# A streaming encoder layer: another loader for the weights, another layout of the bias, and new due times

**Trace summary.** The page is one execution under the profiler, slowest core; times in us unless marked ns, Lnnn a source line. Parts: engine busy times, 40 slices in busy tenths (PEclk is TensorE's granted clock), DMA queues, the critical chain, the costliest instruction groups (busy, mean ns, idle before and its releaser), DMA issues.

```text
span 997.8 us, 31969 instructions; the slowest of 8 cores (985.9 to 997.8 us)
## 1 busy us (share of the span) xinstructions
PE 893.2 (90%) x11880; PEld 624.7 (63%) x11880; DVE 666.7 (67%) x1265; ACT 576.9 (58%) x1155; POOL 278.2 (28%) x431
## 2 busy tenths in 40 slices
PE   1676989999499999999999999999999999999772
PEld 1554765766377666677767767667676766665441
DVE  2477867677276777767777767768676776677442
ACT  3244546666266656666666665756566667656432
POOL 2435412323022222222222222222122222222122
PEclk9788999999799999999999999999999999999887
DMA  9779926775856666756766675665767676556951
GB/s 272 250 245 303 241 52 137 126 138 114 132 115 100 119 145 107 122 114 110 124 114 111 115 126 118 122 118 123 126 119 122 124 119 125 131 122 94 151 98 54
DMA packets 272106, 134.65 MB, mean 135 GB/s; under 512 B 253264, under 2 KB 257744, under 8 KB 268752
## 3 DMA queue, kind: packets, MB, share of 16 engines
q1 hardware_dynamic: 265184, 119.94, 60.9%
q0 software_dynamic: 5904, 6.36, 5.0%
q10 hardware_dynamic: 864, 6.29, 1.9%
HBM read 57.61 MB, written 19.94 MB: 78 GB/s over the span
## 4 chain that ended last, share of the span: by engine, by line
PE 65%; DMA 15%; DVE 7%; issue 4%; SPq 3%; ACT 3%; POOL 1%; DVEq 0%; ACTq 0%; POOLq 0%
PE bk L570 26%; PE bk L664 10%; PE bk L565 7%; DMA PT<-Pe 7%; PE bk L651 5%; PE bk L654 4%; PE scores L601 3%; PE pv L631 3%; DMA late<-rel 3%; PE scores L608 3%; PE bk L674 2%; DMA KC<-wa 2%; SPq L1173 2%; DMA late<-late 1%; DVE nm L953 1%
## 5 line engine op out<-in xcount | busy, mean ns | idle before, releaser
L570 PE MATMUL bk<-xsT,Win 128*128 128x128 bf16 x6336 | 387.6, 222 | 16.9 <-DVE xsT L867 8.4
L570 PEld LDWEIGHTS bk<-xsT,Win 128*128 128x128 bf16 x6336 | 364.9, 99 | 26.7 <-issue 20.0
L786 ACT ACTIVATE Pe<-scores,nm 128x640 bf16<-128x640 f32 (+5 forms) x264 | 197.6, 753 | 105.0 <-DVE nm L953 104.2
L953 DVE TENSOR_REDUCE nm<-scores 128x1 f32<-128x640 f32 (+5 forms) x264 | 193.8, 772 | 55.8 <-PE scores L608 42.6
L664 PE MATMUL bk<-Wg,late 128*128 128x512 bf16 x528 | 130.2, 391 | 12.9 <-DMA late<-late 11.6
L565 PE MATMUL bk<-Win,xsT 128*128 128x512 bf16 x528 | 124.2, 383 | 3.0 <-ACT Win L709 1.6
L1092 POOL TENSOR_TENSOR xr<-xr,gt 128x512 f32<-128x512 f32 x66 | 84.5, 1281 | 116.2 <-DVE gt L997 115.3
L985 DVE SCALAR_TENSOR_TENSOR xr<-bk,st,xr 128x512 f32<-128x512 f32 x66 | 49.2, 749 | 69.3 <-PE bk L654 69.3
L664 PEld LDWEIGHTS bk<-Wg,late 128*128 128x128 bf16 x528 | 50.0, 100 | 69.9 <-issue 19.7
L1059 POOL TENSOR_TENSOR st<-st,cst 128x1 f32<-128x1 f32 x99 | 28.6, 289 | 220.4 <-ACT late L792 136.1
L565 PEld LDWEIGHTS bk<-Win,xsT 128*128 128x128 bf16 x528 | 49.0, 98 | 55.0 <-issue 5.5
(11 more groups left out here) (124 smaller groups left out, 1068.1 us busy)
## 6 DMA issues: line engine op xcount, KB each, us to landing
xr<-xa SPq DMA_DIRECT2D x33, 512.0 KB, 4.4
ya<-xr SPq DMA_DIRECT2D x33, 512.0 KB, 3.1
Wg<-wa SPq DMA_DIRECT2D x6, 1024.0 KB, 15.0
KC<-wa SPq DMA_DIRECT2D x5, 1024.0 KB, 7.2
PT<-Pe SPq DMA_TRANSPOSE x264, 3.2
Wout<-wa SPq DMA_DIRECT2D x4, 1024.0 KB, 15.6
VC<-wa SPq DMA_DIRECT2D x4, 1024.0 KB, 7.5
pT<-pa POOLq DMA_DIRECT2D x33, 64.0 KB, 2.9
```

Source lines behind the costliest of these rows:

```text
L570: i = T_.matmul(bank[:, 128 * j:128 * j + 128], lhsT=Win[:, d, f:f + 128], rhs=X[:, d, :], start=(d == 0), stop=(d == 7), skip_group_check ...
L786: S_.activation(out=Pe[:, j % 2, e, lo:hi], in_=scores_ps[:, e, lo:hi], func=AF.Exp, bias=nm[:, n % 2, h:h + 1], accum_out=su[:, n % 2, h: ...
L953: V_.tensor_reduce(out=nm[:, n % 2, h:h + 1], in_=scores_ps[:, e, keys_from(n):keys_to(n)], axis=mybir.AxisListType.X, op=ALU.max, negate= ...
```

**Starting point.**

| what | value |
|---|---|
| median of the timed runs | 1000.23 us (lowest 998.28) |
| the profiled execution | 998.8 us, span of its slowest core 997.8 us |
| spans of the eight cores | 985.9 to 997.8 us |
| TensorE busy | 893.2 us (90%) |
| VectorE, ScalarE, GpSimd busy | 666.7, 576.9, 278.2 us |
| chain that ended last | TensorE 65%, DMA 15%, VectorE 7%, issue 4% |
| mean DMA rate | 135 GB/s; 272 GB/s in the first 25 us |

**Reference program.**

```python
xn = rmsnorm(x, norm_in)                          # D = 1024
h, b, c, zc, q, k, v, za = split(xn @ w_in)       # eight times 512 columns
yc = b * dwconv3_causal(c * h) * silu(zc)         # convolution branch
# attention: 8 heads of 64, chunks of 64 frames; own chunk and the 8 before
s = q @ k.T / 8 + rel_bias[:, clip(distance, -128, 128) + 128]
ya = softmax(s) @ v * silu(za)
x = x + concat(rms(yc), rms(ya)) @ w_out
x = x + sigmoid(rms(x) @ w_gate) * (p @ w_proj)
y = rmsnorm(x, final_norm)                        # also returned: newest k, v, conv rows
# streams: the same with 512 cached keys and values each, then 32 new ones
```

**Change tried.** The x tiles and the first six weight chunks are issued by SyncE in the order x0, L0, L1, x1, x2, L2, x3, L3, rel, L4, L5; chunks from six on are issued by ScalarE. The small constants go ahead of x0, and GpSimd waits for them only before the streams' convolution state. The bias table now holds one head of a pair in each half of the partitions, with the rounded part and the rest side by side in the free dimension: half the bytes, twice the bias matmuls with 64 rows each in place of 128. In the stream tile the new keys get a block diagonal of 4 x 32 columns in a masked 128, so row maximum and exponential read 640 columns in place of 544, and the new values are read from V directly. Cache pieces are loaded in quarters, those of the first two head pairs spread over tiles 8 to 24. All due times are new.

```diff
-PERIOD = 25.97
+PERIOD = 25.61
...
-SECOND, RAMP = 93.3, 32.51
+SECOND, RAMP = 90.06, 23.75
...
-LOADER = "SP"
+LOADER = "ACT"
...
-    begin = [("x", 0, 0), ("x", 1, 0), ("x", 2, 0), ("x", 3, 0), ("rel", 0, 0)]
+    begin = [("x", 0, 0), ("L", 0, 0), ("L", 1, 0), ("x", 1, 0), ("x", 2, 0), ("L", 2, 0), ("x", 3, 0), ("L", 3, 0), ("rel", 0, 0), ("L", 4, 0), ("L", 5, 0)]
...
-    for c in range(NCHUNK):
-        work["L", c, 0] = (LOADER if c >= 6 else "ACT", 0.45, [("W", i, 0) for i in range(NW) if CHUNK_OF[i] == tenant(c)], c - 40.0, 0.0)
+    for c in range(6, NCHUNK):
+        work["L", c, 0] = (LOADER, 0.45, [("W", i, 0) for i in range(NW) if CHUNK_OF[i] == tenant(c)], c - 40.0, 0.0)
...
-            follows = [(unit, SAMPLE, j - 2)] if j > 1 else [*cast_before(NW), ("P", 8, "q")]
-            work[what, 0, j] = ("POOL", LENGTH[what], follows, due_times(SAMPLE)[unit, SAMPLE, 0] - 40 if j < 2 else due_times(SAMPLE)[unit, SAMPLE, j - 2] + 3, 0.0)
+            for s in range(4):
+                if j > 1:
+                    work[what, s, j] = ("POOL", LENGTH[what], [(unit, SAMPLE, j - 2)], due_times(SAMPLE)[unit, SAMPLE, j - 2] + 3, 0.0)
+                else:
+                    i = 8 * j + 4 * (what == "cv") + s
+                    work[what, s, j] = ("POOL", LENGTH[what], [*cast_before(NW), ("P", 8 + i, "b")], due_times(9 + i)["P", 9 + i, "q"], 0.0)
...
-                    for e in range(2):
+                    for w in range(2):
                         for p, a, b in ((0, 384, 512), (64, 512, 640), (0, 512, 576), (64, 448, 512)):
-                            if a >= keys_from(n):
-                                t = a - 384 - p
-                                i = T_.matmul(scores_ps[p:p + 64, e, a:b], lhsT=both[:], rhs=T[:, 2 * j + e, t:t + b - a], start=False, stop=True, skip_group_check=True, tile_position=(0, p))
+                            for e in range(2):
+                                if a >= keys_from(n):
+                                    t, r = a - 384 - p, slice(64 * e, 64 * e + 64)
+                                    i = T_.matmul(scores_ps[p:p + 64, e, a:b], lhsT=both[r], rhs=T[r, j, w, t:t + b - a], start=False, stop=(w == 1), skip_group_check=True, tile_position=(64 * e, p))
...
-                        for s in range(4):
-                            i = T_.matmul(pv_ps[32 * s:32 * s + 32, c:c + 64], lhsT=PT[0:32, j % 2, e, 4, 32 * s:32 * s + 32], rhs=VN[:, s, c:c + 64],
-                                          start=False, stop=True, skip_group_check=True, tile_position=(0, 32 * s))
+                        i = T_.matmul(pv_ps[:, c:c + 64], lhsT=PT[:, j % 2, e, 4, :], rhs=V[:, n % RING, c:c + 64], start=False, stop=True, skip_group_check=True)
...
+            def mask_streams():
+
+                DVE.wait_ge(s_exp, 8 * SAMPLE)
+                V_.memset(scores_ps[:, :, 512:640], MASK).then_inc(s_mask, 1)
...
-                for h in range(8):
-                    i = V_.tensor_scalar(out=rst[:, h, :], in0=rst[:, h, :], scalar1=sml[:, 132 + h:133 + h], scalar2=None, op0=ALU.subtract)
+                for j in range(4):
+                    i = V_.tensor_scalar(out=rst[:, j, :], in0=rst[:, j, :], scalar1=sml[:, 132 + j:133 + j], scalar2=None, op0=ALU.subtract)
...
-            def move_values(n):
-
-                SP.wait_ge(s_v, n + 1)
-                SP.wait_ge(s_P["z"], n - 1)
-                for s in range(4):
-                    Y_.dma_start(out=VN[:, s, :], in_=V[32 * s:32 * s + 32, n % RING, :]).then_inc(s_vn, 16)
```

**After the run.** Change in run time: -1.5%.

The changed kernel takes 985.12 us (981.99 us at the least) against 999.25 us before (medians of four runs each): ratio 0.9853, 95% interval 0.9804 to 0.9903. So it is faster by 1.5%. The profiled execution took 983.0 us, its slowest core 982.0 us; the mean of the eight cores' spans fell from 990.6 to 973.4 us.

A forecast was written before the change was run, and what follows sets the result against it. The prediction took TensorE to bound the middle of the run, with idle TensorE at the start and transfer waits in the tail. Middle, start and tail summed to 1000 - 8 - 10 - 5 = 977 us, range 958 to 997 us.

The forecast's parts named there:

- The step on the bias: Middle of the run: bias matmuls in overlapping 64x64 quadrants save about 0.06 us per head pair, 8 us in all.
- The step on the start: Start of the run: x ahead, half the bias bytes and later weight chunks on the other queue save 10 us.
- The step on the tail: Tail, stream tile: the 7.10 us move of the new values goes, other waits partly replace it; 5 us saved.
- The case named as the strongest: Sixteen bias matmuls don't overlap, 0.60 instead of 0.30 us: 1025 us; slower by over 2% had chance 0.06.
- The warning that ScalarE would stall in its own order before a chunk: Start: ScalarE may stall before each weight chunk, waiting for casts, which could eat the 10 us gain; no chance given.

**Why the prediction was right on the whole, and wrong in its terms.**

**The outcome.** 977 us were predicted, in a range of 958 to 997 us; 985.12 us were measured. The direction was right and the time lies in the range, but a gain of over 2% was held likelier than not, and the gain is 1.5%: 14 us, where 23 were forecast. That the sum came out near has luck in it: the bias gave 10 to 13 us where 8 were taken, the start nothing of its 10, and the tail about its 5.

**The main cause.** The bias matmuls got shorter: 0.30 to 0.18 us per head pair, times four pairs and 32 tiles 15.4 us of TensorE's work, and with the new due times 10 to 13 us of this reach the end. With the old bias matmuls put back into the changed kernel, and all else as changed, the ratio went from 0.9853 (0.9826 in a second measurement) to 0.9958: that is 10 to 13 us of the 14. The bias alone, in the old order of work, was worth about 6 us (0.9937). In the 18 tiles from 10 to 27 of the 33, where TensorE is nearly full, the shorter matmuls took 2 us off with the old order (473 to 471 us) and 7 with the new (478 to 471 us). With all parts of the change but the old due times the ratio was 1.003. So the due times are needed, but not for the bias alone: this run is 20 us slower than the changed kernel, more than the bias saves.

**The step on the bias** said that matmuls of 64 rows and 64 columns in different quarters of TensorE's array overlap, that the new bias would run at the rate of the score matmuls, and took 0.06 us per pair, 8 us in all. The mechanism was right, the size was not: it measured 0.12 us per pair. Sixteen matmuls of 1536 columns in all took 0.18 us. In sequence they would need 640 ns at a column per cycle and 2.4 GHz, the rate of the wide matmuls here (eight of 512 columns in 1.73 us). So 3.6 run side by side on the average, where the score matmuls at 0.36 us for 2304 columns (960 ns) reach 2.7. The Trainium skill's TensorE page (TensorE: Matmul & The Clock Gate, Part 3: Packing small matmuls) says that matmuls at different tile positions run at once, and gives 3.07 times for four row tiles; this trace agrees with the rule, with 3.6 times for four 64x64 tiles.

**What the step left out** was that a shorter TensorE needs another order. In the middle of the run, over these 18 tiles, the bias went from 21.1 to 12.4 us of TensorE's time (mean of the cores), but the stretch from 473 to 471 us only. TensorE's busy time there fell by 6.7 us, as the new order also puts some 2 us of other work into the stretch, and its idle time rose from 2.7 to 6.4 us, of which waits of the probabilities' products for their transposes from 1.4 to 4.0 us. With the old due times these waits are 7.7 us, and the stretch is 480 us. Each product has its place in a fixed list, so when it waits TensorE waits with it, and what ended that wait is the line to read. Waits for transposes in three kernels, core 2 of each over these 18 tiles: before, changed, and changed with the old due times:

```profile
PE pv L631 <- DMA PT<-Pe: 1.1, 2, 0.5
```

```profile
PE pv L631 <- DMA PT<-Pe: 4.0, 5, 1.1
```

```profile
PE pv L631 <- DMA PT<-Pe: 7.3, 9, 1.6
```

**The step on the start** expected 10 us from x ahead, half the bias bytes and the other queue for the later chunks. This is the step that failed, by the other queue. The softmax of tile 9 ends 6 to 7 us earlier (332 against 338 us), but that is shorter work and not less waiting: up to there TensorE's busy time fell by 7.8 us, 5 of them the cheaper bias (12.0 to 6.8 us), and its idle time is 64.3 us before and 64.5 us after (mean of the cores). Part of what was expected did happen: TensorE's waits for the scaled x fell from 20.4 to 14.1 us and those for its copy from 8.4 to 3.0 us, mean of the cores. But letting ScalarE issue the later weight chunks took it back: idle time before products that wait for transposes of the probabilities was 27.5 us in the first 150 us, 1.4 us before. With these chunks issued by SyncE again, and all else as in the changed kernel, it was 4.8 us, TensorE's idle time up to tile 9 was 54.1 us, the forecast 10 us less, and tile 9 was done at 325 us.

What the traces show of the way: the chunks and the transposes share the DMA engines. Four chunk issues in the timeline of the changed kernel, and the DMA view of the 17 us around them (queue 10 holds ScalarE's loads; the last line is issue to landing of transposes, median in us; the trace has the landing of two of these three):

```profile
87.60 0.33 ACTq L499 DMA_DIRECT2D Wg<-wa  x1
...
90.00 0.35 ACTq L499 DMA_DIRECT2D Wg<-wa  x1
91.83 0.40 ACTq L499 DMA_DIRECT2D KC<-wa  x1
...
96.05 0.34 ACTq L499 DMA_DIRECT2D VC<-wa  x1
```

```profile
q10 hardware_dynamic: 563, 4.09, 80.2%
q1 hardware_dynamic: 884, 0.60, 15.2%
...
PT<-Pe SPq DMA_TRANSPOSE x3, 14.8
```

4 MB take the engines 15 us at the 278 GB/s of this stretch, and the transposes take as long. From 108 to 124 us, with no chunk under way, it is 2.3 us. But that alone is not what ScalarE's queue changed. Next to chunks on their own queue transposes take as long, in the kernel before (issued from 62 to 72 us) and in the changed kernel with SyncE as the loader (45 to 75 us):

```profile
PT<-Pe SPq DMA_TRANSPOSE x4, 18.3
```

```profile
PT<-Pe SPq DMA_TRANSPOSE x8, 14.2
```

There TensorE had other work in its list meanwhile: between 60 and 90 us the kernel before has no wait for a transpose, and with SyncE as the loader 1.2 us of it lie between 45 and 90 us. In the changed kernel it had none, and ScalarE, whose list waits for TensorE, issued no chunk from 96 to 124 us either:

```profile
106.77 0.37 PE L631 MATMUL pv<-V,PT 128*128 128x64 bf16 x4 [9.61 <-DMA PT<-Pe]
...
112.26 0.60 ACT L762 ACTIVATE ev<-bk 128x512 f32<-128x512 f32 x1 [11.77 <-PE bk L568]
...
124.01 0.34 ACTq L499 DMA_DIRECT2D KC<-wa  x1
```

So the last chunk was issued at 133 us; in the kernel before it was 114 us, with SyncE as the loader again 102 us (slowest core of each). That the loader makes these waits is shown by the run; that they come by this circle is read from the traces, and no run separates it. The Trainium skill's page DMA: Bandwidth & Descriptors says under Issuing engines are not separate DMA queues that another issuing engine only saves issue time, and under Queues, rings and completion order that a DMA engine goes round its queues packet by packet. The trace agrees that the queues share the engines; it adds that moving the issue changes when the chunks go, and that was worth 23 us of waits for transposes here.

**The step on the tail** took 5 us for the move of the new values, with other waits partly in its place. It was right: with the move alone taken out of the kernel before, the mean span of the cores was 985.4 us against 989.7 us, 4 us less. The ratio of the slowest cores, 0.9892 (0.9847 to 0.9936), says more, 6 to 15 us, of which the wait in the trace explains only 5. In the changed kernel the stretch behind tile 27 is 6 to 7 us shorter in its two profiled executions; the cheaper bias is 2 us of TensorE's work there.

**The rivals.** The case named as the strongest, sixteen bias matmuls one after another at 0.60 us and 1025 us in all, did not come: 0.18 us. The warning that ScalarE would stall in its own order before a chunk, and eat the gain of the start, did come true, though it stalled waiting for TensorE and not for casts.

**What stays open.** Which of the due times matter was not separated, nor were the new due times tried with the other parts unchanged. Why TensorE's list has nothing else in front of the late transposes with one loader and has with the other was not tested. Nor was x ahead, or the half-size bias load, run by itself. SyncE as the loader gave 979.82 us, ratio 0.9763 (0.9709 to 0.9816); that this is faster than the changed kernel is not settled.

**What to carry to other kernels.**

Small matmuls that leave part of the array idle can share it: here two row halves with two column halves each did twice the columns in 60% of the time. But where engines run fixed lists, a saving on the fullest engine should be followed by sorting the lists again: here the old lists let 6 us of it through, the new ones 10 to 13. And the engine that issues bulk loads decides when they go: here one whose list waits for TensorE issued the last chunk at 133 in place of 102 us, and TensorE waited 23 us more for short transfers beside them.

**What had not been expected of the hardware.**

Two 64-column tiles of 128 rows in turn hardly overlapped: the old bias, 768 columns, took 0.30 us, and one column per cycle at 2.4 GHz is 0.32 us. Tiles of 64 rows in four positions did: 1536 columns in 0.18 us. And 17 us in which four 1 MB chunks were under way held up transposes for 14.8 us (median of two), though these were on another queue and moved little; on the same queue as the chunks it was 14.2 us (of eight) and 18.3 us (of four), and with no chunk under way 2.3 us.
